# A two-layer decoder trunk in fp32: the weights are packed on the host, each chunk contiguous, in the order of the loads

### Which function is being tuned?

```python
def swiglu(h, w_in, w_out):
    g, u = jnp.split(h @ w_in, 2, axis=-1)          # w_in 1024 x 5632
    return (jax.nn.silu(g) * u) @ w_out             # w_out 2816 x 1024
...
for l in range(DEPTH):
    if l == N_A_LAYERS:
        kv = modulate(x, kv_mod[:, 0], kv_mod[:, 1]) @ w_kv_b
    mod = (cond @ w_ada[l] + b_ada[l]).reshape(b, 3 * N_SUB, d)
    h = modulate(x, mod[:, 0], mod[:, 1])
    x = post_norm_residual(x, swiglu(h, w_ffn_in[l, 0], w_ffn_out[l, 0]), mod[:, 2], 0.5, ...)
    h = modulate(x, mod[:, 3], mod[:, 4])
    if l < N_A_LAYERS:
        q, k, v = jnp.split(h @ w_qkv_a[l], 3, axis=-1)
        y = moba_attention(rotary(q), rotary(k), v)
    else:
        y = stick_breaking_attention(split_heads(h @ w_q_b[l - N_A_LAYERS]), k_sh, v_sh)
    x = post_norm_residual(x, merge_heads(y) @ w_o[l], mod[:, 5], 1.0, ...)
    h = modulate(x, mod[:, 6], mod[:, 7])
    x = post_norm_residual(x, swiglu(h, w_ffn_in[l, 1], w_ffn_out[l, 1]), mod[:, 8], 0.5, ...)
```

### What was edited?

The host writes all chunks into one array `w_all` of 164 x 128 x 2,048 fp32, each chunk laid out as the buffer in SBUF holds it. Each chunk is still loaded by two transfers of 512 KB, now the left and the right half of its columns: 4 KB in one run for each partition. Before, the run was 1 KB for `w_ffn_in`, 2 KB for `w_qkv_a`, `w_q_b` and `w_kv_b`, and 4 KB for `w_ffn_out` and `w_o`. The waits ahead of the loads and the order of the chunks stay; the transfer of the larger part of the constants (`cst[:, P:]`) now stands ahead of chunk 7 instead of behind it. The packing is outside the measured time.

```diff
@@ -203,8 +178,7 @@
 FREED_BY = {unit(KV, 0): 1, unit(1, 3): 2, unit(1, 8): 4}
 
 
-def build(nc, x, c, w_ada, b_ada, ln_g, ln_b, w_ffn_in, w_ffn_out, w_qkv_a, w_q_b,
-          w_kv_ada, b_kv_ada, w_kv_b, w_o, consts, out):
+def build(nc, x, c, w_ada, b_ada, ln_g, ln_b, w_kv_ada, b_kv_ada, w_all, consts, out):
     ctx = ExitStack()
     with ctx:
         def sb(name, shape, dt=F32):
@@ -355,26 +329,9 @@
         block = ctx.enter_context(nc.Block())
 
 
-        def rows_by_tile(w):
-            return w.rearrange("(k p) n -> p k n", p=P)
-
         def ada_view(w):
             return w.rearrange("(p k) n -> p k n", k=8)
 
-
-        def inner_chunk(slot, w, start, half):
-            to = slot.rearrange("p (k g n) -> p k g n", k=4, g=2)
-            rows = rows_by_tile(w)[:, 4 * half:4 * half + 4, :]
-            return [(to[:, :, g, :], rows[:, :, start + g * DFF:start + g * DFF + 256]) for g in range(2)]
-
-        def columns_chunk(slot, w, start, half):
-            to = slot.rearrange("p (k n) -> p k n", k=4)
-            rows = rows_by_tile(w)[:, 4 * half:4 * half + 4, start:start + 512]
-            return [(to[:, 2 * i:2 * i + 2, :], rows[:, 2 * i:2 * i + 2, :]) for i in range(2)]
-
-        def rows_chunk(slot, w, start):
-            to = slot.rearrange("p (j n) -> p j n", j=2)
-            return [(to[:, j:j + 1, :], rows_by_tile(w[start + j * P:start + (j + 1) * P, :])) for j in range(2)]
 
         def staged(m):
 
@@ -395,39 +352,15 @@
 
         @block.sync
         def _(sp):
-            def load(n, parts):
+            def load(n):
                 if n >= RAW:
                     sp.wait_ge(w_lo_ready, n - RAW + 1)
                 elif n >= 1:
 
                     sp.wait_ge(acc_steps, 2 * (n + 2) + 2)
-                for dst, src in parts:
-                    sp.dma_start(dst, src).then_inc(raw_in[n % RAW], 16)
-
-            def load_ffn(f):
-                w_in, w_out = w_ffn_in[f // 2, f % 2], w_ffn_out[f // 2, f % 2]
-                for s in range(STEPS):
-                    n = IN_PAIR[f][s]
-                    for half in range(2):
-                        if n > 1:
-                            load(n + half, inner_chunk(slot_of(n + half), w_in, 256 * s, half))
-                    if s:
-                        o = out_chunk(f, s - 1)
-                        load(o, rows_chunk(slot_of(o), w_out, 256 * (s - 1)))
-                    if f == 0 and s == 2:
-                        sp.dma_start(cst[:, P:], consts[:, P:]).then_inc(cst_in, 16)
-                o = out_chunk(f, STEPS - 1)
-                load(o, rows_chunk(slot_of(o), w_out, DFF - 256))
-
-            def load_pairs(pairs, w, starts):
-                for n, start in zip(pairs, starts):
-                    for half in range(2):
-                        load(n + half, columns_chunk(slot_of(n + half), w, start, half))
-
-            def load_wo(layer):
-                for j in range(4):
-                    n = N_WO[layer] + j
-                    load(n, rows_chunk(slot_of(n), w_o[layer], 256 * j))
+                for half in range(2):
+                    cols = slice(1024 * half, 1024 * half + 1024)
+                    sp.dma_start(slot_of(n)[:, cols], w_all[n, :, cols]).then_inc(raw_in[n % RAW], 16)
 
             sp.dma_start(cond[:, :], c.rearrange("a (p k) -> p (a k)", k=8)).then_inc(c_in, 16)
 
@@ -439,34 +372,21 @@
                     sp.dma_start(staged(m)[:, 0, :], src[:, 0, :]).then_inc(staged_in[m], 16)
                     sp.dma_start(staged(m)[:, 1, :], src[:, 1, :]).then_inc(staged_in[m + 1], 16)
 
-            def load_first(n):
-
-                load(n, inner_chunk(slot_of(n), w_ffn_in[0, 0], 256 * (n % 2), n // 2))
-
             def load_x(t):
                 sp.dma_start(x_sb[:, t, :], x[0, t * P:(t + 1) * P, :]).then_inc(x_in[t], 16)
 
-            load_first(0)
+            load(0)
             load_staged(0)
             sp.dma_start(cst[:, 0:P], consts[:, 0:P]).then_inc(cst_in, 16)
             for m in range(1, STAGED):
                 load_staged(m)
             load_x(0)
             load_x(1)
-            load_first(1)
-            load_first(2)
-            load_first(3)
-            load_ffn(0)
-
-            load_pairs(QKV_PAIRS, w_qkv_a[0], (0, D, 512, D + 512, 2 * D, 2 * D + 512))
-            load_wo(0)
-            load_ffn(1)
-
-            load_pairs(KV_PAIRS, w_kv_b, (D, 0, 512, D + 512))
-            load_ffn(2)
-            load_pairs(Q_PAIRS, w_q_b[0], (0, 512))
-            load_wo(1)
-            load_ffn(3)
+            for n in range(1, 7):
+                load(n)
+            sp.dma_start(cst[:, P:], consts[:, P:]).then_inc(cst_in, 16)
+            for n in range(7, N_ALL):
+                load(n)
             for t in range(TT):
                 for half in range(2):
 
@@ -1847,8 +1767,39 @@
             ffn(3, 4)
 
 
-_INS = ["x", "c", "w_ada", "b_ada", "ln_g", "ln_b", "w_ffn_in", "w_ffn_out", "w_qkv_a", "w_q_b",
-        "w_kv_ada", "b_kv_ada", "w_kv_b", "w_o"]
+def packed_weights(w_ffn_in, w_ffn_out, w_qkv_a, w_q_b, w_kv_b, w_o):
+
+    out = np.empty((N_ALL, P, CH), np.float32)
+
+    def place(n, part):
+        out[n] = part.reshape(P, CH)
+
+    def inner_pair(f, s, w):
+        tiles = w.reshape(KT, P, 2, STEPS, 256)
+        for half in range(2):
+            place(half_of(IN_PAIR[f][s], half), tiles[4 * half:4 * half + 4, :, :, s].transpose(1, 0, 2, 3))
+
+    def columns_pair(n, w, start):
+        tiles = w.reshape(KT, P, -1)
+        for half in range(2):
+            place(n + half, tiles[4 * half:4 * half + 4, :, start:start + 512].transpose(1, 0, 2))
+
+    def rows(n, w, start):
+        place(n, w[start:start + 256].reshape(2, P, D).transpose(1, 0, 2))
+
+    for f in range(4):
+        w_in, w_out = w_ffn_in[f // 2, f % 2], w_ffn_out[f // 2, f % 2]
+        for s in range(STEPS):
+            inner_pair(f, s, w_in)
+            rows(out_chunk(f, s), w_out, 256 * s)
+    for pairs, w, starts in ((QKV_PAIRS, w_qkv_a[0], (0, D, 512, D + 512, 2 * D, 2 * D + 512)),
+                             (KV_PAIRS, w_kv_b, (D, 0, 512, D + 512)), (Q_PAIRS, w_q_b[0], (0, 512))):
+        for n, start in zip(pairs, starts):
+            columns_pair(n, w, start)
+    for layer in range(2):
+        for j in range(4):
+            rows(N_WO[layer] + j, w_o[layer], 256 * j)
+    return out
 
 
 def shape_constants():
@@ -1877,12 +1828,13 @@
     nc = bacc.Bacc("TRN2", target_bir_lowering=False, num_devices=1,
                     dynamic_dma_scratch_size=4096)
     arrays, args = {}, []
-    for name in _INS:
-        a = np.ascontiguousarray(inputs[name])
-        arrays["in_" + name] = a
-        args.append(nc.dram_tensor("in_" + name, a.shape, mybir.dt.from_np(a.dtype), kind="ExternalInput").ap())
-    arrays["in_consts"] = shape_constants()
-    args.append(nc.dram_tensor("in_consts", (P, C_ALL), F32, kind="ExternalInput").ap())
+    a = {name: np.asarray(value) for name, value in inputs.items()}
+    a["w_all"] = packed_weights(a["w_ffn_in"], a["w_ffn_out"], a["w_qkv_a"], a["w_q_b"], a["w_kv_b"], a["w_o"])
+    a["consts"] = shape_constants()
+    for name in ("x", "c", "w_ada", "b_ada", "ln_g", "ln_b", "w_kv_ada", "b_kv_ada", "w_all", "consts"):
+        value = np.ascontiguousarray(a[name])
+        arrays["in_" + name] = value
+        args.append(nc.dram_tensor("in_" + name, value.shape, mybir.dt.from_np(value.dtype), kind="ExternalInput").ap())
     args.append(nc.dram_tensor("out", (1, SEQ, D), F32, kind="ExternalOutput").ap())
     build(nc, *args)
     r = run_bass_kernel_spmd(nc, [arrays], core_ids=[0])
```

### Where does the old version spend its time?

How to read it: one execution, slowest core, us unless ns; L and a number is a source line. 1 busy time by engine, 2 the same in 40 slices (tenths; PEclk the granted TensorE clock), 3 DMA queues, 4 the chain that set the end, 5 groups by cost and what they waited for, 6 DMA issues and landing times.

```text
span 1034.2 us, 12480 instructions
## 1 busy us (share of the span) xinstructions
PE 1008.3 (97%) x4768; PEld 832.3 (80%) x4768; DVE 781.2 (76%) x915; ACT 524.7 (51%) x843; POOL 86.0 (8%) x160
## 2 busy tenths in 40 slices
PE   4999999999999999999999999999999999999997
PEld 3878888888888888888878888888888878888885
DVE  6888677879876897768887587777888977545485
ACT  1645453566465753545465644443568764434432
POOL 0011111000000011111000011111010010000000
PEclk9999999999999999999999999999999999999999
DMA  9999899846775499998928499989846748556541
GB/s 352 376 380 379 300 301 312 304 162 225 261 246 163 145 383 342 295 310 304 337 82 304 142 359 300 306 301 308 304 157 217 241 140 298 185 182 202 176 151 41
DMA packets 147491, 265.62 MB, mean 257 GB/s; under 512 B 8424, under 2 KB 98920, under 8 KB 147432
## 3 DMA queue, kind: packets, MB, share of 16 engines
q1 hardware_dynamic: 124448, 182.87, 52.2%
q0 software_dynamic: 20928, 75.53, 20.9%
q10 hardware_dynamic: 2056, 6.42, 1.9%
HBM read 263.75 MB, written 1.05 MB: 256 GB/s over the span
## 4 chain that ended last, share of the span: by engine, by line
PE 82%; DVE 9%; ACT 4%; issue 2%; DMA 2%; SPq 0%; DVEq 0%; ACTq 0%
PE psum L1419 17%; PE psum L1421 17%; PE psum L1420 17%; PE psum L1515 8%; PE psum L1517 8%; PE psum L1516 8%; DVE w_lo L951 2%; DMA raw<-in_w_ffn_in 2%; PE psum L1554 2%; ACT w_hi L584 1%; ACT psum L698 1%; DVE qT L1143 1%; PE psum L1454 1%; DVE qT L1144 1%; DVE tmp L972 1%
## 5 line engine op out<-in xcount | busy, mean ns | idle before, releaser
L951 DVE TENSOR_TENSOR w_lo<-raw,w_hi 128x2048 fp32r<-128x2048 f32 x164 | 371.5, 2286 | 61.2 <-ACT w_hi L584 61.1
L1419 PE MATMUL psum<-w_hi,hT_hi 128*128 128x512 f32 x896 | 355.6, 397 | 0.3
L1421 PE MATMUL psum<-w_hi,hT_lo 128*128 128x512 f32 x896 | 350.0, 391 | 0.0
L1420 PE MATMUL psum<-w_lo,hT_hi 128*128 128x512 f32 x896 | 349.0, 390 | 0.0
L584 ACT ACTIVATE w_hi<-raw 128x2048 fp32r<-128x2048 f32 x164 | 309.4, 1915 | 11.9 <-DMA raw<-in_w_ffn_in 9.6
L590 ACT ACTIVATE tmp<-psum 128x256 f32<-128x256 f32 x88 | 33.6, 383 | 338.4 <-PE psum L1421 338.4
L1421 PEld LDWEIGHTS psum<-w_hi,hT_lo 128*128 128x128 f32 x896 | 168.2, 188 | 35.9
L1419 PEld LDWEIGHTS psum<-w_hi,hT_hi 128*128 128x128 f32 x896 | 168.3, 188 | 35.4 <-issue 2.3
L1420 PEld LDWEIGHTS psum<-w_lo,hT_hi 128*128 128x128 f32 x896 | 168.5, 188 | 33.0
L1515 PE MATMUL psum<-w_hi,a_hi 128*128 128x512 f32 x368 | 147.8, 402 | 0.0
L1517 PE MATMUL psum<-w_hi,a_lo 128*128 128x512 f32 x368 | 143.8, 391 | 0.0
(11 more groups left out here) (166 smaller groups left out, 772.5 us busy)
## 6 DMA issues: line engine op xcount, KB each, us to landing
raw<-in_w_ffn_in SPq DMA_DIRECT2D x176, 512.0 KB, 5.6
raw<-in_w_ffn_out SPq DMA_DIRECT2D x88, 512.0 KB, 6.2
ada<-in_w_ada POOLq DMA_DIRECT2D x72, 512.0 KB, 6.0
qT<-in_w_ada POOLq DMA_DIRECT2D x56, 512.0 KB, 4.8
raw<-in_w_qkv_a SPq DMA_DIRECT2D x24, 512.0 KB, 4.8
raw<-in_w_o SPq DMA_DIRECT2D x16, 512.0 KB, 4.7
raw<-in_w_kv_b SPq DMA_DIRECT2D x16, 512.0 KB, 5.1
raw<-in_w_ada SPq DMA_DIRECT2D x4, 1024.0 KB, 16.3
```

The lines of the kernel that those rows point to most:

```text
L951: nc.vector.tensor_tensor(lo_of(n), slot_of(n), hi_of(n).bitcast(F32), ALU.subtract)\
L1419: nc.tensor.matmul(dst, s_hi, m_hi, start=start, stop=False)
L1420: nc.tensor.matmul(dst, s_hi, m_lo, start=False, stop=False)
L1421: return nc.tensor.matmul(dst, s_lo, m_hi, start=False, stop=stop)
```

### How long did it take before?

| what | value |
| --- | --- |
| time, median of 3 (range) | 1035.98 us (1035.92 to 1036.16) |
| span of the profiled execution | 1034.2 us |
| PE / PEld busy | 1008.3 us (97%) / 832.3 us (80%) |
| DVE / ACT busy | 781.2 us (76%) / 524.7 us (51%) |
| q1, the SyncE queue: packets, MB, share of 16 engines | 124448, 182.87, 52.2% |
| q0, the GpSimd queue: the same | 20928, 75.53, 20.9% |
| packets under 512 B / under 2 KB / all | 8424 / 98920 / 147491 |
| transfers, mean over the span | 257 GB/s |

### What happened to the run time?

Change in run time: -0.25%.

With the packed array the kernel takes 1033.28 us against 1035.98 before (medians of 9 executions each), a ratio of 0.9975 with a 95% interval of 0.9965 to 0.9985: 2.7 us faster. One of its nine executions took 5831.03 us, at a full granted clock and for no reason that is on record; the other eight lie between 1033.14 and 1036.49 us.

The account below looks back on a forecast made before the run. The prediction took TensorE to bound the kernel after the start, with gains only in the first 60 us. The wait's 1.7 us plus the first chunk's 0.3 made 2.0 us saved: 1034.0 us, range 1032.6 to 1035.7.

Parts of the forecast that it names:

- TensorE sets the end and later savings are worth nothing: Whole span: TensorE is busy 1008 of 1034 us, so the change can pay only in the first 60 us.
- the packed loads run at the rate of the 4 KB rows: Loads in the first 60 us: 4 KB runs lift the 364 GB/s of `w_ffn_in` rows up to 410.
- the chunk behind the wait lands about 2 us earlier: Landing at 54.6 us: six 1 MB chunks, 6.29 MB, take 15.3 us instead of 17.3.
- the way to a slower kernel: Longer weight packets delay `w_ada` rows, VectorE's sums and low halves, so TensorE waits repeatedly: about 1039 us; slower, chance 0.05.
- the wait costs 1.7 us: TensorE's wait behind the late weight chunk, 1.7 us, should go whole.
- the first chunk brings 0.3 us: Start of the chain: the first chunk, 5.5 us of transfer, lands some 0.3 us earlier and the first product moves with it.

### Why the time fell by 2.7 us, and where the prediction was right and wrong

**The main cause.** The change pays in the first 60 us alone, through the length of the contiguous runs in which the transfers move the weights. Before, the last of five early chunks of `w_ffn_in` landed at 54.56 us; ScalarE stood idle 3.75 us for it, and TensorE then waited near 58 us for work that stood behind its copy. Runs of 4 KB instead of 1 KB in these five end that wait: with only those five packed the kernel fell from 1035.82 to 1033.81 us. With everything packed but 1 KB pieces in those five it took 1035.46, where a fully packed kernel beside it took 1033.44. The rest goes with the first chunk, as far as the profiled executions show: its transfer fell from 5.51 to 4.93 us and the first product moved from 35.61 to 35.02 us. The sum is 0.59 + 2.15 = 2.7 us, the measured difference. By a kernel with only the first six chunks of `w_ffn_in` packed, 1033.63 us, the other 158 add nothing that can be measured.

**That TensorE sets the end and later savings are worth nothing: right.** From the first product of the second matrix (`w_ffn_out` of the first FFN), near 60 us, to the end it is 974 us in every kernel, within 0.2 us, although the weight queue sends 50,720 packets instead of 124,448.

**That the packed loads run at the rate of the 4 KB rows, 410 GB/s for 364: right, and the cause is the length.** The rate from 35 to 40 us rose from 364 to 411 GB/s. It stayed at 408 where the rows of a chunk lay 1.34 MB apart, and fell to 349 (30 to 35 us) where a contiguous megabyte was read in pieces of 1 KB. The DMA engines were as busy at the low rate as at the high one (share 1.10 and 1.03), so a short piece takes more of their time per byte. The Trainium skill, DMA: Bandwidth & Descriptors, "Why small descriptors are slow (HBM only)", gives as one mechanism a fixed overhead of about 3 cycles per packet beside 32 bytes a cycle; an estimate from that page is 35 cycles for 1 KB and 131 for 4 KB, so 0.94 of the rate, and the trace agrees in direction only: 349 / 410 is 0.85.

**That the chunk behind the wait lands about 2 us earlier: under-sized.** This is chunk 6, the last of the five. It landed at 54.56 us before and at 49.0 after, 5.5 us earlier. The working took six chunks at the rate of the 1 KB rows, but the first of them had landed at 7.17 us, ahead of the rows of `w_ada`; for the five that were left its own rates give 1.6 us. The rate between 30 and 35 us was lower, 350 GB/s, and at the first half of chunk 5, the one before it, which landed at 44.4 us before and at 42.4 after, the lead was 2.1 us. Up to there the weights had the DMA engines to themselves, so this part is the rate's. The other 3.4 us grew while a second queue moved as well. That second cause was named in the prediction as the way to a slower kernel: longer weight packets take a larger turn against the rows of `w_ada` on the GpSimd queue. They do. In the profile a packet is one piece, and between 45 and 50 us the two queues moved this before (packets, MB, share of the 16 engines):

```profile
q0 software_dynamic: 404, 1.52, 78.1%
q1 hardware_dynamic: 448, 0.44, 26.6%
```

and this after:

```profile
q0 software_dynamic: 326, 1.17, 58.4%
q1 hardware_dynamic: 290, 0.86, 44.0%
```

The queues take turns about packet for packet, 404 to 448 and 326 to 290, so the weight queue got under a fourth of the bytes with 1 KB pieces (0.44 of 1.96 MB) and two fifths with 4 KB (0.86 of 2.03). The Trainium skill, DMA: Bandwidth & Descriptors, "Queues, rings and completion order", says that each engine goes round robin between its queues a packet at a time, and by its words a packet is a group of typically 9 to 17 descriptors. The counts, of single pieces, agree with equal turns; how many pieces a turn takes they do not show. But the feared harm did not come: the weights were what TensorE waited for, and the rows of `w_ada`, which landed 8.0 us after their issue instead of 7.1 (the median of the four into `ada` between 40 and 56 us), made nobody on the chain wait. No run parts the two causes, as both come from the same length. The kernel with 1 KB pieces in all chunks of `w_ffn_in` had no wait near 58 us, with chunk 6 only about 2.2 us earlier against TensorE's own work (an estimate, 1.1 us from its copy and 1.2 from TensorE's slower start). That suggests that the 2.1 us of the rate would have been enough.

**That the wait costs 1.7 us: under-sized.** The list of TensorE's waits counts the idle time alone. From the transposes to the next product it was 2.50 us before and 0.35 after, so the wait was worth 2.15 us.

**That the first chunk brings 0.3 us: under-sized.** It brought 0.59 in the profiled pair, since the transfer gained 0.58 us. With that chunk alone packed the first product moved by 0.47 us and the median by 0.30 (1035.52 against 1035.82), which the interval, 0.9989 to 1.0006, does not part from nothing. How much the start gives varies by some tenths between programs: 34.98 to 35.37 us for the first product in the five kernels that read the first chunk in runs of 4 KB.

**The predicted time,** 1034.0 us with 1032.6 to 1035.7, stood on terms of 1.7 and 0.3; with 2.15 and 0.59 it would have been 1033.2. The path was right and both terms were too small. The measured 1033.28 lies inside the range; the 0.25% that it is faster falls where a chance of 0.42 had been given, against 0.53 for within 0.2%, and the interval of 0.15% to 0.35% leaves that bound inside.

### What carries over to other kernels?

Ask where on the path a transfer is late before making transfers better: here 158 of 164 weight chunks were packed for nothing that could be measured, and the six at the start brought the gain. Where loads are late and the engines are full, lengthen the run that each partition reads: 4 KB ran at 407 to 411 GB/s and 1 KB at 349 to 368, and nothing between was tried. Whether the runs lie side by side was of no account, to the 0.2 us seen here, at the one distance tried, 1.34 MB. And when two queues load at once, the length of the pieces also sets how they share the engines, so lengthen those of the queue that the chain waits for, and price a wait of TensorE by the distance between the products around it, not by its idle time alone.

### What was not expected of the hardware?

A few executions of several kernels lie 1 to 4 us over the rest, and the profiled one of the kernel with 1 KB pieces in all chunks of `w_ffn_in` (1037.50 us) shows one way to it. Busy time by stretch (PE, PEld, DVE, ACT, POOL, then granted clock, DMA share, GB/s):

```profile
29.00:30.00 1.00, 0.57 (x6) 0.27 (x3) 0.90 (x2) 0.00 (x0) 0.00 (x0) 1.00 0.98 370
30.00:31.00 1.00, 0.00 (x0) 0.00 (x0) 0.96 (x2) 0.00 (x0) 0.00 (x0) 1.00 1.08 363
31.00:32.00 1.00, 0.68 (x6) 0.68 (x7) 0.93 (x2) 0.00 (x0) 0.00 (x0) 1.00 1.10 353
...
35.00:36.00 1.00, 1.00 (x7) 1.00 (x6) 1.00 (x4) 0.78 (x2) 0.00 (x0) 0.50 1.10 346
```

The products on zeros that fill TensorE's time at the start were done 1.75 us before VectorE's sums were ready. TensorE stood still around 30.5 us, and from 33.6 us the granted clock was 0.50, its level of 1.2 GHz, until 40.4 us. The first real product started at 38.06 us instead of 35.61. In the kernel before, the lower level had come earlier and longer, from 21.2 to 28.0 us against 23.3 to 26.7. It lay there on the 16 short products ahead of the products on zeros, which took 3.57 us instead of 2.01, and on the first of the products on zeros, which began at 25.14 us instead of 23.45. So only 0.28 us were left idle, and the clock stayed at 1.00 (2.4 GHz) afterwards. In these two executions, then, the low clock ahead of the gap covered it, and the high one opened it. Whether this is what made most executions of the kernel with 1 KB pieces longer is not settled: no other execution of it was profiled. Its first work on TensorE began at 11.0 us instead of 10.3, and nothing was run on that alone.
